# Gathering and combining tokens by plain f32 products instead of a rounded part and a remainder

### Which function is being tuned?

```python
def _moe(h, router_w, router_b, w_gate_up, b_gate_up, w_down, b_down):
    t = h.reshape(n_tok, d)                                   # 256 x 1024
    logits = t @ router_w + router_b
    top_val, top_idx = lax.top_k(logits, TOP_K)               # 4 of 32 experts
    gates = jax.nn.softmax(top_val, axis=-1)
    ...
    gu = jnp.einsum('nrd,ndf->nrf', xb, w_gate_up[block_e]) + b_gate_up[block_e][:, None, :]
    gate = jnp.minimum(gu[..., :EXPERT_FF], SWIGLU_LIMIT)
    up = jnp.clip(gu[..., EXPERT_FF:], -SWIGLU_LIMIT, SWIGLU_LIMIT)
    act = (up + 1.0) * gate * jax.nn.sigmoid(SWIGLU_ALPHA * gate)
    y = jnp.einsum('nrf,nfd->nrd', act, w_down[block_e]) + b_down[block_e][:, None, :]
    y_assign = y.reshape(n_blocks * MOE_BLOCK, d)[dest].reshape(n_tok, TOP_K, d)
    out = jnp.einsum('tkd,tk->td', y_assign, gates)
for l in range(DEPTH):                                        # 2 layers
    ...
    x = x + mix @ w_out[l]
    x = x + _moe(_rms_norm(x, norm2_g[l]), ...)
```

### What does the change do?

The gather reads one f32 tensor of normalised tokens, and the combination one f32 tensor of outputs; each product is done once. ScalarE scales the left 512 output columns from bank 1, VectorE the right 512 from bank 2; in a layer's last group ScalarE also scales the last 256 columns. The products of an extra job (a group for an expert with more tokens than its slots) change in the same way, and the gather of a job has 128 columns, no longer the same 128 twice. Unused tensors keep the places of the others in SBUF.

```diff
-        xs2 = sb("token_parts", 2, TT, D, dt=F32R)
-        sm = sb("selection", 2, TT, SEQ, dt=F32R)
-        y_lo1 = sb("down_rest_b", FF * 2, dt=F32R)
+        xs = sb("normalised_x", TT, D)
+        sb("mixing_only_a", TT, D)
+        sm = sb("selection", 2, TT, SEQ)
+        sb("mixing_only_b", FF * 2)
...
-        y_hi = sb("down_part", D, dt=F32R)
+        y = sb("down_out", D)
...
-        home = sb("slot_home", SEQ, dt=F32R)
-        y_lo = [sb("down_rest_a", FF * 2, dt=F32R), y_lo1]
+        home = sb("slot_home", SEQ)
+        sb("mixing_only_c", FF * 2)
...
                         for t in range(TT):
-                            for n in range(2):
-                                mm = pe.matmul(bank[b][:, dt * SEQ:dt * SEQ + SEQ], xs2[:, n, t, k * P:k * P + P],
-                                               sm[:, par or 0, t, :], start=(t == 0 and n == 0),
-                                               stop=(t == 1 and n == 1))
+                            mm = pe.matmul(bank[b][:, dt * SEQ:dt * SEQ + SEQ], xs[:, t, k * P:k * P + P],
+                                           sm[:, par or 0, t, :], start=(t == 0), stop=(t == 1))
...
                 def combine_columns(h, c0, c1):
 
                     for t in range(TT):
-                        for part in (y_hi[:, h * 512 + c0:h * 512 + c1], y_lo[h][:, c0:c1]):
-                            mm = pe.matmul(bank[4 + 2 * t + h][:, c0:c1], home[:, t * P:t * P + P], part,
-                                           start=False, stop=False, skip_group_check=True)
+                        mm = pe.matmul(bank[4 + 2 * t + h][:, c0:c1], home[:, t * P:t * P + P],
+                                       y[:, h * 512 + c0:h * 512 + c1], start=False, stop=False, skip_group_check=True)
...
-                        pe.wait_ge(*y_rd.at(l, 2 * p.n + h + 1))
-                        pe.wait_ge(*ylo_ok.at(l, 2 * p.n + h + 1))
+                        pe.wait_ge(*(right_y if h else left_y).at(l, p.n + 1))
...
-                def rest_of_tokens(t, cols):
-                    dve.wait_ge(*x0_ok.at(l, t + 1))
-                    return dve.scalar_tensor_tensor(xs2[:, 1, t, cols], x[:, t, cols], rstd[:, 2 + t:3 + t],
-                                                    xs2[:, 0, t, cols], ALU.mult, ALU.subtract)
...
-                        dve.scalar_tensor_tensor(y_lo[h][:, :], bank[1 + h][:, :], gcol[:, 0:1], y_hi[:, h * 512:h * 512 + 512],
-                                                 ALU.mult, ALU.subtract).then_inc(ylo_ok.sem, 1)
+                def right_out(p):
+
+                    dve.wait_ge(*gc_ok.at(l, p.n + 1))
+                    dve.wait_ge(*acc_ps.at(l, p.n))
+                    if p.n < GROUPS - 1:
+                        dve.wait_ge(*dn_ps.at(l, 2 * p.n + 2))
+                        dve.tensor_scalar(y[:, 512:D], bank[2][:, :], gcol[:, 0:1], None, ALU.mult).then_inc(right_y.sem, 1)
+                    else:
+                        dve.wait_ge(*dn_q.at(l, 1))
+                        dve.tensor_scalar(y[:, 512:768], bank[2][:, 0:256], gcol[:, 0:1], None, ALU.mult).then_inc(y_q.sem, 1)
...
-                def down_out(p):
...
+                def left_out(p):
+
+                    act.wait_ge(*gc_ok.at(l, p.n + 1))
+                    act.wait_ge(*acc_ps.at(l, p.n))
+                    act.wait_ge(*dn_ps.at(l, 2 * p.n + 1))
+                    act.activation(y[:, 0:512], bank[1][:, :], ACT.Copy, scale=gcol[:, 0:1]).then_inc(left_y.sem, 1)
+                    if p.n == GROUPS - 1:
+                        act.wait_ge(*dn_ps.at(l, 2 * p.n + 2))
+                        act.activation(y[:, 768:D], bank[3][:, 0:256], ACT.Copy, scale=gcol[:, 0:1]).then_inc(right_y.sem, 1)
```

More of the change, by code:

```diff
@@ L278, in build @@
         third_in = counter("last_group_down_third_quarters", 64)
-        dn_q, y_q, ylo_q = (counter("last_third_quarter_product", 1), counter("last_third_quarter_first_part", 1),
-                            counter("last_third_quarter_second_part", 1))
+        dn_q, y_q = counter("last_third_quarter_product", 1), counter("last_third_quarter_scaled", 1)
         ms_ok = counter("squares_summed", 5)
@@ L313, in build @@
         gT_ps, gT_ok = counter("gates_transposed", 1), counter("gatesT_copied", 1)
-        x0_ok, x1_ok = counter("x_first_part", 2), counter("x_second_part", 3)
+        xs_ok = counter("x_normalised", 2)
         bsrc_in, brow_ok = counter("b_gate_up_landed", 16), counter("bias_rows_steps", 6)
@@ L326, in build @@
         gc_ok, home_ok = counter("slot_gates", GROUPS, base=1), counter("slot_homes", GROUPS, base=1)
-        ylo_ok = counter("down_second_part", 2 * GROUPS, base=1)
-        dn_ps, y_rd = counter("down_product", 2 * GROUPS, base=1), counter("down_first_part", 2 * GROUPS, base=1)
+        dn_ps = counter("down_product", 2 * GROUPS, base=1)
+        left_y, right_y = counter("down_left_scaled", GROUPS, base=1), counter("down_right_scaled", GROUPS, base=1)
         acc_ps, x_ok = counter("combined", GROUPS, base=1), counter("x_added", 4, base=3)
@@ L337, in build @@
                                             counter("job_slot_homes", 1), counter("job_slot_gates", 1))
-        job_dn, job_hi, job_lo = (counter("job_down_product", 2, base=1), counter("job_down_first_part", 2),
-                                  counter("job_down_second_part", 2, base=1))
+        job_dn, job_left, job_right = (counter("job_down_product", 2, base=1), counter("job_left_scaled", 1),
+                                       counter("job_right_scaled", 1, base=1))
         job_acc = counter("job_combined", 1, base=1)
@@ L777, in gather @@
                     if b != 3 and par is not None:
-                        pe.wait_ge(*ylo_ok.at(l, 2))
+                        pe.wait_ge(*left_y.at(l, 1))
                     if b == 3 and par is not None:
@@ L830, in turn @@
                     pe.wait_ge(*gm_ok.at(l, p.batch + 1))
-                    pe.wait_ge(*y_rd.at(l, 2 * p.n))
-                    pe.wait_ge(*ylo_ok.at(l, 2 * p.n))
+                    pe.wait_ge(*left_y.at(l, p.n))
+                    pe.wait_ge(*right_y.at(l, p.n))
                     for f in range(2):
@@ L885, in combine @@
                             pe.wait_ge(*y_q.at(l, 1))
-                            pe.wait_ge(*ylo_q.at(l, 1))
                             combine_columns(1, 0, 256)
-                        pe.wait_ge(*y_rd.at(l, 2 * p.n + h + 1))
-                        pe.wait_ge(*ylo_ok.at(l, 2 * p.n + h + 1))
+                        pe.wait_ge(*(right_y if h else left_y).at(l, p.n + 1))
                         mm = combine_columns(h, 256 if last and h else 0, 512)
@@ L893, in combine @@
                     mm.then_inc(acc_ps.sem, 1)
-                pe.wait_ge(*x0_ok.at(l, 2))
-                pe.wait_ge(*x1_ok.at(l, 2))
+                pe.wait_ge(*xs_ok.at(l, 2))
                 pe.wait_ge(*sm_ok.at(l, 1))
@@ L902, in _ @@
                         turn_gates()
-                        pe.wait_ge(*x1_ok.at(l, 3))
                 pe.wait_ge(*brow_ok.at(l, 6))
@@ L985, in gather_job @@
                         for t in range(TT):
[L986 to L990, removed]
+                            mm = pe.matmul(bank[3][:, dt * SEQ:dt * SEQ + P], xs[:, t, k * P:k * P + P], sm[:, 1, t, 0:P],
+                                           start=(t == 0), stop=(t == 1))
                     mm.then_inc(job_gth.sem, 1)
@@ L1009, in finish @@
                     pe.wait_ge(*job_step.at(n, 3))
-                    pe.wait_ge(*y_rd.at(l, 2 * GROUPS))
-                    pe.wait_ge(*ylo_ok.at(l, 2 * GROUPS))
-                    pe.wait_ge(*job_lo.at(n, 0))
+                    pe.wait_ge(*left_y.at(l, GROUPS))
+                    pe.wait_ge(*right_y.at(l, GROUPS))
+                    pe.wait_ge(*job_right.at(n, 0))
                     for f in range(2):
@@ L1027, in finish @@
                     for h in range(2):
[L1028 to L1033, removed]
+                        pe.wait_ge(*(job_right if h else job_left).at(n, 1))
+                        mm = combine_columns(h, 0, 512)
                         if h == 0:
@@ L1047, in _ @@
             dve.sem_inc(x_ok.sem, 3)
-            for c in (gu_rd, act_ok, home_ok, ylo_ok, job_step, job_lo):
+            for c in (gu_rd, act_ok, home_ok, right_y, job_step, job_right):
                 dve.sem_inc(c.sem, 1)
@@ L1283, in _ @@
                 added(10, 2)
-                rest_of_tokens(0, slice(0, D)).then_inc(x1_ok.sem, 1)
                 x_turned(1, 1)
@@ L1325, in _ @@
                 step(dve.tensor_scalar(ntop[:, :].unsqueeze(2), top[:, :, 0:1], -1.0, None, ALU.mult))
-                rest_of_tokens(1, slice(0, D // 2)).then_inc(x1_ok.sem, 1)
                 def gate_steps():
@@ L1371, in spread_gates @@
                             src, dst = (a.rearrange("p t (e s) -> p t e s", e=n) for a in (src, dst))
-                            ins = dve.tensor_tensor(dst, src.bitcast(F32),
```

(53 more changed lines are left out.)

### Where does the old version spend its time?

The page is one execution under the profiler, slowest core; times in us unless marked ns, Lnnn a source line. Parts: engine busy times, 40 slices in busy tenths (PEclk is TensorE's granted clock), DMA queues, the critical chain, the costliest instruction groups (busy, mean ns, idle before and its releaser), DMA issues.

```text
span 681.0 us, 9688 instructions
## 1 busy us (share of the span) xinstructions
PE 649.0 (95%) x3506; PEld 331.3 (49%) x3506; DVE 306.7 (45%) x797; ACT 164.5 (24%) x403; POOL 74.7 (11%) x102
## 2 busy tenths in 40 slices
PE   6999999999999999999699999999999999999984
PEld 3478454635445444444255855555544444444422
DVE  1357773744453332223152976556454233332313
ACT  2013452312221111113121054241211122221111
POOL 1045423000000000000010662220000000000000
PEclk9999999999999999999999999999999999999997
DMA  8991196289999999999999507933999999999994
GB/s 330 430 423 79 69 426 258 78 325 394 403 425 423 426 424 425 430 418 421 406 422 431 221 1 294 383 140 141 419 388 394 429 425 421 428 422 423 421 414 167
DMA packets 30082, 234.95 MB, mean 345 GB/s; under 512 B 3344, under 2 KB 3984, under 8 KB 8912
## 3 DMA queue, kind: packets, MB, share of 16 engines
q1 hardware_dynamic: 30032, 234.29, 83.8%
HBM read 233.23 MB, written 1.05 MB: 344 GB/s over the span
## 4 chain that ended last, share of the span: by engine, by line
PE 75%; DMA 14%; SPq 4%; DVE 4%; issue 2%; POOL 0%; DVEq 0%; ACT 0%; POOLq 0%
PE bank L820 22%; DMA ring<-experts 12%; PE bank L849 9%; PE bank L679 7%; PE bank L578 7%; PE bank L786 7%; PE bank L592 6%; PE bank L876 4%; PE bank L606 4%; SPq L432 2%; DMA ring<-w_in 2%; PE bank L834 1%; PE bank L858 1%; PE bank L807 1%; PE bank L527 1%
## 5 line engine op out<-in xcount | busy, mean ns | idle before, releaser
L820 PE MATMUL bank<-ring,tokens 128*64 128x512 f32 (+1 forms) x768 | 142.4, 595 | 0.0
L1469 DVE TENSOR_SCALAR slot_home<-bank 128x256 fp32r<-128x256 f32 x26 | 11.0, 424 | 157.0 <-PE bank L836 157.0
L820 PE MATMUL bank<-gate_up_slot,tokens 128*64 128x512 f32 (+1 forms) x160 | 71.0, 595 | 3.6 <-DMA ring<-experts 3.6
L820 PEld LDWEIGHTS bank<-ring,tokens 128*64 128x64 f32 (+1 forms) x768 | 41.2, 123 | 67.3 <-issue 67.2
L820 PE MATMUL bank<-slot,tokens 128*64 128x512 f32 (+1 forms) x160 | 71.1, 595 | 0.0
L849 PE MATMUL bank<-ring,act_turned 128*64 128x512 f32 (+1 forms) x352 | 65.7, 597 | 0.9 <-ACT act_turned L1756 0.9
L786 PE MATMUL bank<-selection,token_parts 128*128 128x256 f32 x448 | 65.9, 292 | 0.0
L786 PEld LDWEIGHTS bank<-selection,token_parts 128*128 128x128 f32 x448 | 56.6, 190 | 18.2 <-issue 18.0
L1756 ACT COPY act_turned<-bank 128x256 f32<-128x256 f32 x26 | 9.7, 372 | 226.0 <-PE bank L836 226.0
L679 PE MATMUL bank<-area,hT 128*128 128x512 f32 x128 | 59.7, 604 | 1.0 <-DVE x L1233 1.0
L578 PE MATMUL bank<-ring,hT 128*128 128x512 f32 x128 | 56.8, 600 | 1.6 <-DMA ring<-w_in 1.4
(11 more groups left out here) (276 smaller groups left out, 867.9 us busy)
## 6 DMA issues: line engine op xcount, KB each, us to landing
ring<-experts SPq DMA_DIRECT2D x80, 1024.0 KB, 15.5
ring<-experts SPq DMA_DIRECT2D x24, 2048.0 KB, 21.2
ring<-w_in SPq DMA_DIRECT2D x15, 1152.0 KB, 19.3
slot<-experts SPq DMA_DIRECT2D x16, 1024.0 KB, 17.8
gate_up_slot<-experts SPq DMA_DIRECT2D x6, 2048.0 KB, 19.7
slot<-experts SPq DMA_DIRECT2D x6, 2048.0 KB, 20.9
area<-w_out SPq DMA_DIRECT2D x2, 4096.0 KB, 32.0
hT<-experts SPq DMA_DIRECT2D x8, 1024.0 KB, 20.4
```

The lines of the kernel that those rows point to most:

```text
L820: mm = pe.matmul(bank[0][c:c + w, :], xT[:, p.par, k, p.off + c:p.off + c + w], up_w[slot_of(j)][:, k * 2 * FF:(k + 1) * 2 * FF], start=False,
L1469: dve.tensor_scalar(home[:, :], bank[2][:, 0:SEQ], 0.0, None, ALU.is_gt).then_inc(home_ok.sem, 1)
```

### How long did it take before?

| | |
|---|---|
| median time of three runs | 682.3 us |
| profiled execution, time / span | 682.82 us / 681.0 us |
| PE busy | 649.0 us (95%), x3506 |
| DVE busy | 306.7 us (45%), x797 |
| ACT busy | 164.5 us (24%), x403 |
| DMA, mean | 345 GB/s, 234.95 MB |
| L786 gather, x448, 128x128 by 128x256 fp32r | 65.9 us busy, mean of one 292 ns |
| L876 combination, first parts, 128x128 by 128x512 (+1 form), x108 | 41.7 us busy, mean of one 388 ns |
| L578 projection, x128, 128x128 by 128x512 f32 | 56.8 us busy, mean of one 600 ns |
| L1779 ACT, rounded part of the output, x50 | 34.4 us busy, mean of one 688 ns |
| L1481 DVE, remainder of the output (down_rest_a), x26 | 19.5 us busy, mean of one 750 ns |

### What happened to the run time?

New time over old: 1.106, so slower.

The changed kernel takes 755.49 us (median of four runs, 754.5 to 756.32), the kernel before 683.01 us beside it: a ratio of 1.106 (95% interval 1.1035 to 1.1085), 72.5 us slower.

A forecast was written before the change was run, and what follows sets the result against it. TensorE and the weight stream run level, the stream setting the pace from 520 us. TensorE savings of 3.0 us before that plus 0.5 at layer ends make 3.5, less a little: 682.3 becomes 679.0 us, range 677.2 to 681.2.

The forecast's parts named there:

- The price of an f32 product: Gather: 0.240 us for two products becomes 0.216 in plain f32, saving 0.096 a block; combination: 1.84 becomes 1.72, saving 0.12.
- What bounds the kernel: Expert stage: TensorE and weight stream run level; savings after the stream takes over become DMA waits, so 3.0 us counts.
- VectorE's remainders of the tokens: Before the gather: they lie beside the warming products, so dropping them frees nothing there.
- the ends of the layers: Remainder no longer stands between scaling and combination: an estimated 0.25 us each, 0.5 in all.
- The way to the slower side: Plain f32 products alternating with expert products cost 0.26 us, each gather block loses 0.08, about 684; slower had chance 0.09.

### Why was the prediction wrong?

The forecast was 679.0 us, faster; the kernel takes 755.49, slower, against 683.01 before. The cause is what a plain f32 product costs on TensorE: 0.432 us at 256 columns, where the two fp32r products that it replaces cost 0.240 together. A record below is one MATMUL entry of the profile.

- **The price of an f32 product: the step that failed.** The prediction priced a gather product in plain f32 at 0.216 us and one in the combination at 0.43, by dividing the time of a run of projection records (20.72 us for 96, 13.73 for 32) by the count of records. It took a record for a product. TensorE leaves two records for each f32 product, and one for each fp32r product. The right prices are 2 x 0.216 = 0.432 us and 2 x 0.429 = 0.858 us, against 2 x 0.120 = 0.240 and 2 x 0.230 = 0.460 for the two fp32r products that they replace. So a gather product went from 0.240 to 0.432 us, not to 0.216, and one of the combination from 0.460 to 0.858, not to 0.43. The fp32r side had been divided rightly, since there one record is one product, and so the comparison was between two whole fp32r products and half of an f32 one.
- **What could have shown it before.** The projection's loop has 96 products, and the profile counted 192 records for its line. For the gather before the change, 448 records stood for 448 fp32r products in the code. The trace of the changed kernel shows the same from the other side: half the products, and 3506 TensorE records as before.
- **How the two kinds of product compare.** At 256 columns an f32 product adds 0.432 us and an fp32r product 0.120, a factor of 3.6; at 512 columns 0.858 and 0.230, a factor of 3.7. The traces show the f32 product as two records, not as four. The Trainium skill, "FP8 and Floating Point Precision", section "TensorE Precision Notes", has true FP32 as 4 passes through the array, and a reduced precision that reads the four bytes of an FP32 value and truncates it. If fp32r is that reduced precision and takes one pass, the page gives an estimate of a factor of 4; the measured 3.6 and 3.7 lie a little below it. No run here shows the passes themselves.
- **The main cause, and its size.** The gather's 448 records went from 0.120 to 0.216 us each, which is 43 us. The combination's 216 went from 0.230 to 0.429 (16 of them, half as wide, to half of that), which is 41 us. Together that is 84 us by the chain, and TensorE's busy time rose by 82.5. Of these 82.5 us, 10.8 were hidden in idle time of TensorE, 6.1 of them waits for the experts' weights, so 71.7 us reached the span. With f32 products in the gather alone the kernel took 33.7 us more, in the combination alone 30.6 us more. With the whole change in place but the operands in fp32r and each product issued twice (the remainders left out) it took 682.61 us beside 683.47 for the kernel before.
- **What bounds the kernel: right for savings, and one-sided.** The prediction said that TensorE and the weight stream run level and that saved TensorE time soon turns into waits for DMA. With the operands in fp32r and each product issued only once, TensorE worked 40.2 us less and the time fell by 9.6 us, to 673.83; TensorE's waits for the experts' weights grew from 5.3 to 33.8 us on two lines. The prediction didn't say what follows when TensorE gets more to do by tens of us. Before the change both were full at once (at 200 to 250 us TensorE had no gap and the stream ran at 426 GB/s), so little but the waits that were there could hide added time. At 150 to 200 us the stream fell from 405 GB/s before to 346 in the changed kernel, and no wait for the experts' weights was left.
- **The engines beside.** The prediction said that VectorE's remainders of the tokens free nothing at the gather. With the whole change in place, fp32r operands and each product issued twice, VectorE works 283.8 us instead of 306.7, and the ratio to the kernel before is 1.0006 (0.9981 to 1.003), which agrees. It also allowed 0.5 us in all at the ends of the layers, where the remainder of the output no longer stands before the combination. The waits show about twice that: TensorE waited 1.1 us for that remainder in the kernel before, in two waits, and has no such wait in the changed one. Whether it shortens the kernel is not resolved, as it is smaller than the interval.
- **The way to the slower side that the prediction named.** It was that f32 products cost more when they alternate with the narrow expert products, 0.26 us instead of 0.216, which came to 684. This mechanism didn't appear: a gather block of eight records between gate_up and down takes 1.73 us, 0.216 a record, as in the projection. The one behind down takes 0.20 us more, and it did so before the change as well (1.15 against 0.95). So the kernel is slower, but not by this way: there were twice as many records as the prediction counted.

### What carries over to other kernels?

Before a price is read as busy time or chain time divided by a count of records, count the products in the code for the same line: here two records stood for one f32 product and one for one fp32r product. Splitting an f32 operand into a rounded part and a remainder, with a one-hot matrix on the other side, costs two fp32r products, 0.240 us at 256 columns, where one plain f32 product costs 0.432. Here the split paid for itself, since VectorE, which made the remainders, was busy for only 45% of the span and off the path; where that engine sets the pace, no run shows it. Where two resources run level, as TensorE and the weight stream did here, most of a saving on one is lost to waits for the other, but an addition is paid nearly in full: 40.2 us less of TensorE bought 9.6 us, 82.5 us more cost 71.7.

### What did the runs show of the hardware?

The two records of an f32 product were the surprise. The second thing is TensorE's granted clock after a wait. In the kernel with fp32r operands and each product issued once, TensorE idles for 12.98 us up to 279.66 us, until weights land. Its windows around that wait (us, busy PE, PEld, DVE, ACT, POOL, PEclk, DMA share, GB/s):

```profile
255.00:266.00 11.00, 11.00 (x73) 4.24 (x69) 2.99 (x8) 2.68 (x7) 0.00 (x0) 1.00 1.00 419
266.00:272.00 6.00, 0.68 (x3) 0.24 (x2) 1.00 (x3) 0.00 (x0) 0.00 (x0) 0.82 1.03 436
272.00:280.00 8.00, 0.34 (x1) 0.10 (x1) 0.00 (x0) 0.00 (x0) 0.00 (x0) 0.50 0.99 420
280.00:289.00 9.00, 9.00 (x67) 2.31 (x67) 0.00 (x0) 0.00 (x0) 0.00 (x0) 0.81 1.02 431
289.00:300.00 11.00, 11.00 (x55) 4.58 (x56) 4.00 (x10) 2.68 (x7) 0.00 (x0) 1.00 1.00 417
```

The clock falls to 0.50, which is 1.2 GHz, during the wait, averages 0.81 in the 9 us after it and is back at 1.00, which is 2.4 GHz, in the last window. In the chain of the same kernel the 64 gate_up records (L818) behind the wait take 8.63 us, those of an earlier group 7.05:

```profile
239.63 7.05 PE bank L818 x64
...
280.24 8.63 PE bank L818 x64
```

So TensorE works 1.6 us longer for the same products behind this wait. The second layer has a wait like it, and 64 gate_up records behind it take 8.52 us. Whether this reaches the kernel's time no run shows: the stream, which TensorE was waiting for, ran at 431 GB/s all the while. The Trainium skill, "TensorE: Matmul & The Clock Gate", section "What's actually happening", says that the clock depends on how busy the engine has been recently; the windows agree.
